# First projection tiles in six chunks of two or four row blocks, and three small parameter loads behind them

**Trace summary.** How to read it: one execution, slowest core, us unless ns; L and a number is a source line. 1 busy time by engine, 2 the same in 40 slices (tenths; PEclk the granted TensorE clock), 3 DMA queues, 4 the chain that set the end, 5 groups by cost and what they waited for, 6 DMA issues and landing times.

```text
span 1683.7 us, 23718 instructions
## 1 busy us (share of the span) xinstructions
PE 1590.7 (94%) x10374; PEld 1070.4 (64%) x10374; DVE 687.0 (41%) x991; ACT 387.0 (23%) x398; POOL 43.6 (3%) x79
## 2 busy tenths in 40 slices
PE   8999999999999999999999988998898899889985
PEld 8999999999999999983533523434234234225322
DVE  6547678648585575554511110121021111103606
ACT  6444555523354332330000000000000000000000
POOL 2000000012000000000000000000000000000000
PEclk9999999999999999999999999999999999999998
DMA  8675465579656759979999999999999999999996
GB/s 254 187 213 164 137 189 162 151 203 329 195 162 179 232 180 306 285 284 385 429 428 427 427 428 429 429 429 428 428 429 429 429 428 429 428 429 428 428 415 216
DMA packets 252719, 545.86 MB, mean 324 GB/s; under 512 B 6080, under 2 KB 219152, under 8 KB 228320
## 3 DMA queue, kind: packets, MB, share of 16 engines
q1 hardware_dynamic: 245888, 527.06, 82.9%
q0 software_dynamic: 4640, 15.47, 2.9%
q10 hardware_dynamic: 2112, 2.16, 0.4%
HBM read 537.73 MB, written 6.95 MB: 323 GB/s over the span
## 4 chain that ended last, share of the span: by engine, by line
PE 74%; DMA 22%; DVE 2%; issue 0%; ACT 0%; DVEq 0%; ACTq 0%
PE bank L608 12%; PE bank L609 12%; PE bank L961 12%; PE bank L610 12%; DMA ring_low<-wu 10%; PE bank L893 10%; DMA ring_high<-wu 9%; PE bank L867 5%; PE bank L1015 3%; PE bank L651 2%; DMA ring_high<-wd 1%; DMA ring_low<-w_in 1%; DMA reg_uv<-x_t 1%; PE bank L979 0%; PE bank L1009 0%
## 5 line engine op out<-in xcount | busy, mean ns | idle before, releaser
L610 PE MATMUL bank<-x_hi,w_lo 128*128 128x264 f32 x1216 | 344.3, 283 | 0.0
L608 PE MATMUL bank<-x_hi,w_hi 128*128 128x264 f32 x1200 | 343.4, 286 | 0.1
L609 PE MATMUL bank<-x_lo,w_hi 128*128 128x264 f32 x1200 | 340.0, 283 | 0.0
L1236 DVE TENSOR_TENSOR w_lo<-ring_low,w_hi 128x2048 fp32r<-128x2048 f32 x107 | 244.8, 2289 | 153.1 <-ACT w_hi L1068 152.6
L893 PE MATMUL bank<-ring_low,reg_pk 128*64 128x512 f32 x1008 | 225.4, 595 | 34.7 <-DMA ring_low<-wu 28.5
L893 PE MATMUL bank<-ring_high,reg_pk 128*64 128x512 f32 x1024 | 228.2, 595 | 26.0 <-DMA ring_high<-wu 26.0
L1068 ACT CAST w_hi<-ring_low 128x2048 fp32r<-128x2048 f32 x107 | 203.6, 1903 | 138.5 <-PE bank L610 87.2
L610 PEld LDWEIGHTS bank<-x_hi,w_lo 128*128 128x128 f32 x1216 | 228.0, 187 | 0.0
L608 PEld LDWEIGHTS bank<-x_hi,w_hi 128*128 128x128 f32 x1200 | 226.1, 188 | 1.2 <-issue 0.8
L609 PEld LDWEIGHTS bank<-x_lo,w_hi 128*128 128x128 f32 x1200 | 226.2, 189 | 0.1
L893 PEld LDWEIGHTS bank<-ring_low,reg_pk 128*64 128x64 f32 x1008 | 69.4, 137 | 186.3 <-issue 125.7
(11 more groups left out here) (337 smaller groups left out, 1727.8 us busy)
## 6 DMA issues: line engine op xcount, KB each, us to landing
ring_low<-w_in SPq DMA_DIRECT2D x76, 1024.0 KB, 5.8
ring_high<-wg SPq DMA_DIRECT2D x34, 2048.0 KB, 35.3
ring_low<-wu SPq DMA_DIRECT2D x33, 2048.0 KB, 27.9
ring_high<-wd SPq DMA_DIRECT2D x32, 2048.0 KB, 33.2
ring_low<-wd SPq DMA_DIRECT2D x31, 2048.0 KB, 31.3
ring_low<-wg SPq DMA_DIRECT2D x30, 2048.0 KB, 35.3
ring_high<-wu SPq DMA_DIRECT2D x30, 2048.0 KB, 26.8
ring_low<-wo SPq DMA_DIRECT2D x16, 1024.0 KB, 6.7
```

What stands on the lines that cost most here:

```text
L608: pe.matmul(out, hi[k], of_hi[:, k, :], start=(k == 0), stop=False)
L609: pe.matmul(out, hi[k], of_lo[:, k, :], start=False, stop=False)
L610: mm = pe.matmul(out, lo[k], of_hi[:, k, :], start=False, stop=(k == kk - 1))
L1236: dve.tensor_tensor(lo_of(q), raw_of(q), hi_of(q).bitcast(F32), ALU.subtract).then_inc(lo_ready, 1)
```

**Starting point.**

| What | Value |
|---|---|
| Time, median of 3 (lowest to highest) | 1690.29 us (1689.28 to 1691.51) |
| The profiled execution's own time | 1685.43 us |
| Its span, mean granted TensorE clock | 1683.7 us, 0.995 |
| TensorE busy over the span | 1590.7 us (94%) |
| Chain that ended last | PE 74%, DMA 22%, DVE 2% |
| DMA rate, mean over the span | 324 GB/s |
| TensorE busy from 12 to 30 us | 17.83 of 18 us |
| Granted clock in every stretch from 0 to 60 us | 1.00 |
| Warm-up matmuls | 1.10 us, for 6.70 us |
| Issue of the parameter loads on GpSimd | 1.32 to 3.10 us; 5.3, 5.7 and 6.7 us to landing |
| Issue of tile 5's load, behind the first three tiles | 28.93 us |

**Task.**

```python
# x: 264 x 2048, w_in: 2048 x 10240
proj = x @ w_in
u_pre, v_pre, q_pre, f_pre, i_pre, g_pre, gate_a, gate_b = split(proj)
y_a = chunk_spatial_gating(u_pre, v_pre, ...)
y_b, S_new = hgrn2_mix(q_pre, f_pre, i_pre, g_pre, lb, norm_g, S0)
merged = sigmoid(gate_a) * (y_a @ w_out_a) + sigmoid(gate_b) * (y_b @ w_out_b)
x = layer_norm(ALPHA * x + merged @ w_o)
x = layer_norm(ALPHA * x + moe(x))     # 16 experts, top-1 group of 4, top-2 experts in it
```

**Patch.** The sizes of the chunks stand in a list, `CUTS`: blocks 0-1, 2-3, 4-5, 6-7, 8-11 and 12-15. All four engines and the loads follow it. The warm-up has 15 matmuls instead of 18. GpSimd issues the three parameter loads after its constants, once the low part of the last chunk of `x` is made.

```diff
-WARM_UP = 18
+WARM_UP = 15
+CUTS = (0, 2, 4, 6, 8, 12, 16)
+CHUNKS = len(CUTS) - 1
...
-            return buf[:, 4 * c:4 * c + 4, P * q:P * q + P]
+            return buf[:, CUTS[c]:CUTS[c + 1], P * q:P * q + P]
...
-            for c in range(4):
+            for c in range(CHUNKS):
                 col = TILE_COL[0] * P
-                sp.dma_start(first_raw[:, 4 * c:4 * c + 4, :], w_in[4 * P * c:4 * P * (c + 1), ...
+                sp.dma_start(first_raw[:, CUTS[c]:CUTS[c + 1], :], w_in[P * CUTS[c]:P * CUTS[c + 1], ...
...
-            with nc.allow_non_contiguous_dma("small parameters"):
-                pool.dma_start(lbw[:, 0, :], lbl).then_inc(par_in, 16)
-                pool.dma_start(ngain, normg).then_inc(par_in, 16)
-                pool.dma_start(w00b, w00.partition_broadcast(P)).then_inc(par_in, 16)
             link(pool.memset(ident[:, :], 0.0))
...
             pool.nop().then_inc(consts, 1)
+
+            pool.wait_ge(xl_ready, CHUNKS)
+            with nc.allow_non_contiguous_dma("small parameters"):
+                pool.dma_start(lbw[:, 0, :], lbl).then_inc(par_in, 16)
+                pool.dma_start(ngain, normg).then_inc(par_in, 16)
+                pool.dma_start(w00b, w00.partition_broadcast(P)).then_inc(par_in, 16)
...
-                    for k in range(4 * c, 4 * c + 4):
+                    for k in range(CUTS[c], CUTS[c + 1]):
                         pe.matmul(out, hi[:, k, :], x_hi[:, k, :], start=(k == 0), stop=False)
...
-            for c in range(4):
-                act.dma_start(raw_x[:, 4 * c:4 * c + 4, :], ...).then_inc(x_in[c], 16)
-            for c in range(4):
+            for c in range(CHUNKS):
+                part = slice(CUTS[c], CUTS[c + 1])
+                act.dma_start(raw_x[:, part, :], ...).then_inc(x_in[c], 16)
+            for c in range(CHUNKS):
+                part = slice(CUTS[c], CUTS[c + 1])
                 act.wait_ge(x_in[c], 16)
-                act.copy(x_hi[:, 4 * c:4 * c + 4, :], raw_x[:, 4 * c:4 * c + 4, :]).then_inc(xh_ready, 1)
+                act.copy(x_hi[:, part, :], raw_x[:, part, :]).then_inc(xh_ready, 1)
```

More of the change, by code:

```diff
@@ L169, in chunk @@
         def chunk(buf, c):
-            return buf.rearrange("p (k n) -> p k n", k=KD)[:, 4 * c:4 * c + 4, :]
+            return buf.rearrange("p (k n) -> p k n", k=KD)[:, CUTS[c]:CUTS[c + 1], :]
         def chunk_of(buf, q, c):
-            return buf[:, 4 * c:4 * c + 4, P * q:P * q + P]
+            return buf[:, CUTS[c]:CUTS[c + 1], P * q:P * q + P]
         def raw_count(q):
@@ L337, in build @@
         psum = [ctx.enter_context(nc.psum_tensor(f"bank{b}", [P, 512], F32)) for b in range(8)]
-        x_in = [sem(f"x_in{q}") for q in range(4)]; side_in = sem("side_in"); par_in = sem("par_in"); ws_ready = sem("ws_ready"); ln1_in = sem("ln1_in"); router_in = sem("router_in")
+        x_in = [sem(f"x_in{q}") for q in range(CHUNKS)]; side_in = sem("side_in"); par_in = sem("par_in"); ws_ready = sem("ws_ready"); ln1_in = sem("ln1_in"); router_in = sem("router_in")
         landed = [sem(f"landed{s}") for s in range(8)]
         w_used = sem("w_used"); once_in = {7: sem("once_in7"), 9: sem("once_in9")}
-        first_in = [sem(f"first_in{c}") for c in range(4)]; first_hi = sem("first_hi"); first_lo = sem("first_lo")
+        first_in = [sem(f"first_in{c}") for c in range(CHUNKS)]; first_hi = sem("first_hi"); first_lo = sem("first_lo")
         raw_in = [sem(f"raw_in{s}") for s in range(4)]; hi_ready = sem("hi_ready"); lo_ready = sem("lo_ready")
@@ L387, in _ @@
         def _(sp):
-            for c in range(4):
+            for c in range(CHUNKS):
                 col = TILE_COL[0] * P
-                sp.dma_start(first_raw[:, 4 * c:4 * c + 4, :], w_in[4 * P * c:4 * P * (c + 1), col:col + FIRST * P].rearrange("(k p) n -> p k n", p=P)).then_inc(first_in[c], 16)
+                sp.dma_start(first_raw[:, CUTS[c]:CUTS[c + 1], :], w_in[P * CUTS[c]:P * CUTS[c + 1], col:col + FIRST * P].rearrange("(k p) n -> p k n", p=P)).then_inc(first_in[c], 16)
             def weights(experts, m):
@@ L778, in _ @@
                         mm = pe.matmul(out, lo[:, k, :], x_hi[:, k, :], start=False, stop=(k == KD - 1))
-                    if c == 3:
+                    if c == CHUNKS - 1:
                         mm.then_inc(gemm, 1)
@@ L1068, in hi_part @@
                     act.copy(hi_of(q), raw_of(q)).then_inc(hi_ready, 1)
-            for c in range(4):
-                act.dma_start(raw_x[:, 4 * c:4 * c + 4, :], x_t[4 * P * c:4 * P * (c + 1), :].rearrange("(k p) t -> p k t", p=P)).then_inc(x_in[c], 16)
-            for c in range(4):
+            for c in range(CHUNKS):
+                part = slice(CUTS[c], CUTS[c + 1])
+                act.dma_start(raw_x[:, part, :], x_t[P * CUTS[c]:P * CUTS[c + 1], :].rearrange("(k p) t -> p k t", p=P)).then_inc(x_in[c], 16)
+            for c in range(CHUNKS):
+                part = slice(CUTS[c], CUTS[c + 1])
                 act.wait_ge(x_in[c], 16)
-                act.copy(x_hi[:, 4 * c:4 * c + 4, :], raw_x[:, 4 * c:4 * c + 4, :]).then_inc(xh_ready, 1)
+                act.copy(x_hi[:, part, :], raw_x[:, part, :]).then_inc(xh_ready, 1)
                 act.wait_ge(first_in[c], 16)
@@ L1241, in _ @@
             dve.memset(up[:, 0:4096], 0.0).then_inc(zeroed, 1)
-            for c in range(4):
-                part = slice(4 * c, 4 * c + 4)
+            for c in range(CHUNKS):
+                part = slice(CUTS[c], CUTS[c + 1])
                 dve.wait_ge(xh_ready, c + 1)
```

**Predicted.** Bound first by loads and the ScalarE/VectorE split, then TensorE. First matmul 1.7 us earlier, but loads limit the gain to about 1.5 us, or 0.6 us without regained transfer; likeliest 1.3 us gives 1689.0 us, range 1686.6 to 1691.2 us.

**Outcome.** Change in run time: -0.25%.

The changed kernel takes 1686.38 us (median of 20 executions, 1684.59 to 1687.63), against 1690.32 us (20 executions, 1687.49 to 1691.82) for the kernel before. The ratio is 0.9975, 95% interval 0.9969 to 0.9981: 0.25% faster, 3.9 us between the medians.

A forecast was written before the change was run, and what follows sets the result against it.

The forecast's parts named there:

- The sum: First three tiles: gain about 1.5 us with lost transfer back, only 0.6 us without; likeliest 1.3 us.
- the strongest way to a slower time: First projection: TensorE's clock drops to half for some 48 matmuls, adding 5.9 us less the gain, giving 1694.8 us.
- The first cast: ScalarE's cast of the first chunk of x, at 7.67 us before, starts 0.3 us earlier.
- six load issues on ScalarE: Start of ScalarE: six issues cost about 5.25 us, four 3.50 us; table load ends near 7.3, against 5.6 us.
- new steps of 0.6, 0.7 and 0.4 us: Cast, subtraction and part of weight subtractions before the first matmul, about halved by two row blocks: 1.4 us less.
- The data's share: The gain counted from earlier data at the kernel's start: likeliest 1.3 us.
- the transfer: Slices from 6 to 9 us: some 0.4 MB or 1.0 us lost while parameter loads land, regained by moving them.
- Tile 3's low part: First projection: ready at 28.1 us before, near 27.1 us with the transfer back; 0.6 us slack limits the gain.
- the gain lasts to the end: Behind tile 3: TensorE, or loads released by it, set the pace, so the whole gain is kept.

**Why the prediction was wrong.**

The prediction was a gain of 1.3 us, 1689.0 us with a range of 1686.6 to 1691.2 us, most likely within 0.2%. Measured were 1686.38 us and 0.25% faster. The direction was right; the size, the lower end of the range and the chance of 0.06 for over 0.2% were not.

**Main cause.** The change ends the first three tiles of the first projection earlier, and the rest of the kernel keeps that lead. Their end is read at the load that is issued as soon as they are done: at 27.83 us with the change. In four traced executions of the kernel before it stands at 28.93 and 29.26 us where TensorE's clock was up, and at 30.73 and 31.36 us where the clock was at 1.2 GHz over the first matmuls, which then took 0.22 us each instead of 0.12. So the change wins 1.1 to 1.4 us where the clock was up, because the data come sooner and TensorE starts at 7.90 instead of 10.79 us, and 2.9 to 3.5 us where it was low. The lead lasts: from that load to the end all nine traces take 1654.8 to 1657.4 us, and the differences go with stretches of low clock near 745 to 790 and 1640 us, which come with the change and without it. The traced execution of the kernel before that comes nearest to its median (1689.87 us) is the one with the end at 31.36 us; against it, 3.5 of the 3.9 us between the medians are seen.

The change acts on the low clock in two ways, and neither is fully shown. It makes a low clock rarer by the mean granted clock: of 59 executions of the kernel before 39 have 0.991 or 0.992, of the 20 of the changed kernel none is below 0.993. And it can absorb one: with its warm-up cut to 9 matmuls the clock was low from 9 to 12.4 us, and the three tiles still ended at 27.36 us, because waits for the last chunks went away instead; in that one trace the last data also came 1.45 us sooner. It does not absorb every one: with the six chunks but the parameter loads back at the front, the clock was low at 20.5 us and the end came at 31.03 us.

**The step that failed: the low clock of the kernel before was put at nothing.** The sum counted the earlier data alone, 1.3 us. It was taken from a profiled execution of 1685.43 us with the clock at 1.00 in every early stretch, and subtracted from a median of 1690.29 us; the 4.9 us between the two were left unread. In two of four traced executions the low clock put the end of the three tiles 1.5 to 2.4 us later. At equal clock the changed kernel is still 1.7 us faster (at 0.994, 1685.71 against 1687.45 us) and 2.7 us faster (at 0.993, 1686.96 against 1689.70 us). This comparison is coarse: one step of 0.001 in the mean clock is 1.7 us of a span of 1684 us.

**The clock was named on the wrong side.** It stood in the prediction as the strongest way to a slower time, through a shorter warm-up and gaps between the small chunks, at 5.9 us. But TensorE already waited 2.98 us ahead of the first chunk, and in another execution the clock was low behind such a wait of 2.95 us; the change cuts it to 1.53 us. Filling the wait with 28 warm-up matmuls alone, no data earlier, took the kernel before from 1690.87 to 1688.81 us, just clear of the noise. The fear was not empty: in the kernel with the six chunks and the parameter loads at the front, the clock did fall behind a gap of 2.05 us between chunks.

**The start was mis-sized.** The first cast was expected 0.3 us earlier, because six load issues on ScalarE were put at 5.25 us by scaling four. They took 3.94 us; four took 3.50 us in that profile and 3.66 to 3.90 us in five other executions with four issues. So the cast came 1.6 us earlier (6.05 instead of 7.67 us) and the first matmul at 7.90 us, not 9.1 us. The steps from that cast to the first matmul took 1.3 us less (1.85 instead of 3.12 us); the prediction's own new steps of 0.6, 0.7 and 0.4 us make 1.3 us less too, not the 1.4 us that it wrote.

**What held, in part by luck.** The data's share, forecast as 1.3 us, is 1.1 to 1.4 us. But two misses cancel in it: TensorE started 2.9 us earlier instead of 1.7, and then waited 1.35 and 0.33 us for the last two chunks, which the sum did not have. The moved parameter loads gave the transfer back: alone they brought the second chunk's cast from 12.43 to 11.62 us, 0.8 us where 1.0 us was expected. Tile 3's low part, named as the limit at 27.1 us, is ready at 27.68 us (25.39 + 2.29), and the tile's first matmul stands at 27.74 us; the waits ahead of the last chunks had cost more by then. That the gain lasts to the end held.

**What stays open.** How often the clock falls in the first projection was not counted: four executions of before and one of the changed kernel were traced. The four of before (1685.43 to 1689.87 us) are all faster than its median and average 30.07 us at the end of the three tiles, which leaves 2.2 us of gain seen on average, against 3.9 us between the medians; none with a mean clock of 0.991 was traced. Nor is it shown why moving the parameter loads alone, with a wait of 3.62 us in its trace, still gives 1688.18 us.

**What to carry to other kernels.**

When the profiled execution is several microseconds faster than the timed median, ask what the median has that the profile lacks; per-execution clocks and a second and third trace of the unchanged kernel answer it. An earlier start of TensorE can be worth more than the time by which it ends up ahead, where the waits that it meets later take up a stretch of low clock; one trace here shows it. Gains of two parts that act on the same stretch need not add up: alone they measured 3.4 and 2.7 us, together 3.9 us, though the noise of 1.5 us in each leaves room.

**What the runs showed of the hardware.**

The same kernel does not get the same clock in the same place each time. Unchanged, it ran the first chunk's matmuls at 0.12 us in two traces and at 0.22 us in two, with a wait of about 3 us (2.95 to 3.23 us) ahead of them in three and of 4.61 us in the fourth. Behind a wait of 2.05 us the clock was down at 20.5 us in the kernel with the six chunks and the parameter loads at the front; behind 1.53 and 1.35 us it stayed up in the changed kernel's trace. The Trainium skill, on its page "TensorE: Matmul & The Clock Gate", in the section "Part 1: The HAM clock gate (the "warmup" mystery)", says of a kernel's start that one and the same kernel runs a different number of matmuls at the low clock from run to run. These traces show the same behind a wait: behind the first chunk's wait the low clock lasted not at all in two of the four executions, and to 14.7 and 16.8 us in the others.

Small loads can cost far more than their bytes. The three parameter loads of 4 KB each took 5.3 to 8.0 us to land among the large loads at the front (six traces), and the rate fell to 207 GB/s in one slice of the first; behind the last chunk they landed in 2.3 to 4.5 us (three traces), and with them moved alone the second chunk of `x` came 0.8 to 1.3 us sooner.
